# A chunked recurrence on the tensor engine: stacked 128-row operands, 128x128 key transposes, the inverse fed from the other half of the partitions

## The chip, the cores and the metric

One core of a Trainium2 chip runs the whole program. The metric is the device time in microseconds of one execution, as a median over runs. All times below are microseconds unless marked ns.

## What is computed

Two blocks of a network run one after the other on 512 tokens (and, in the first, 256 context tokens) of width 1024. Nearly all of it stays as it is. The part that changes is the recurrence in the first block, in fp32, with 8 heads of 64, in two directions (`reverse` for the second), first over the context, then over the tokens:

```python
def wkv_scan(state0, r, decay, kk, b, v, k, reverse):
    def step(S, inp):
        r_t, w_t, kk_t, b_t, v_t, k_t = inp
        sa = jnp.einsum("bhvk,bhk->bhv", S, kk_t)
        S = (S * w_t[:, :, None, :] - sa[..., None] * b_t[:, :, None, :]
             + v_t[..., None] * k_t[:, :, None, :])
        return S, jnp.einsum("bhvk,bhk->bhv", S, r_t)
    ...
for d in range(N_DIR):
    decay = jnp.exp(-DECAY_SCALE * jax.nn.sigmoid(lp["w0"][d] + jnp.tanh(w_lo) @ lp["w_up"][d]))
    a = jax.nn.sigmoid(lp["a0"][d] + a_lo @ lp["a_up"][d])
    k_d = k * (1 + (a - 1) * lp["k_a"])
    state, y = wkv_scan(init[d], rh, to_heads(decay), kk, kk * to_heads(a), vh, to_heads(k_d), reverse=(d == 1))
```

## The kernel before

The kernel is written engine by engine, with semaphores by hand; `done(name, d, count)` is a wait for one of them. Each engine executes its list in order.

The recurrence is cut into chunks of `L = 64` steps: `NCC = 4` chunks of context, then `NCX = 8` of tokens, `NC = 12` in all. The 8 heads lie as `NJ = 4` pairs: one head of a pair in partitions 0 to 63, the other in 64 to 127 (`HALVES`). The two directions are the scans d=0 and d=1. Each engine runs the loop `for n in range(-2, NC)` written out, in a pipeline: turn n prepares chunk q = n+2, inverts the triangular matrix of chunk m = n+1, and applies chunk n to the state.

TensorE's order in a turn (lines 994 to 1046): `state_in` (state and values into the updates), `nx`(2), `updates`, `dx`(2), `ada_parts` (a piece of an unrelated product, n = -1 to 6), `state_terms` (the change of the state), `nx`(3), `turned` d=0 (transposes of the keys), `dx`(3), `ada_select`, `turned` d=1, `results` (from n = 4), `nx`(4), `dx`(4), `nx`(5), `scores_b` of both, `dx`(5), `scores_k` d=0, `nx`(6), `scores_k` d=1, `dx`(6). `nx`(l) and `dx`(l) are the two products of level l of the inverse, for both directions; between them VectorE does `w_out`(l) (a mask on the result of `nx`), and after `dx` `x_out`(l) and `x_turned`(l) (an addition and a 32x32 transpose). All products but `ada_*` are 64x64 tiles: the head in the lower half of the partitions uses rows and columns 0 to 63, the other 64 to 127. `tiles` (line 786) issues 8 such calls, one per pair and half. Chunks of the context need 64 columns of scores, chunks of the tokens 128 (`n = 2L`).

Scores: `scores_b` makes `bank[d][0]` from the keys `bh` and `ktrt` (which holds `kt` and, for tokens, `rt`), `scores_k` makes `bank[d][1]` from `kh`. `scores_out` masks them into `nr` and `kr` (VectorE; ScalarE for `nr` of the context).

GpSimd makes the operands of chunk q (lines 1930 to 1963): `kt`, the undecayed `bh`, `bh` itself, `rt`, the undecayed `kh`, `kh`, each once per direction over 128 partitions and 256 elements. `bh` and `kh` have one buffer and wait for `turned`. ScalarE does `update_in` (the updates out of PSUM, twice per direction), `decay_exps`, the copy `ada_row`, `tok_out` (the transposed keys out of PSUM), `keys_in`, `first_result`, and for context chunks `scores_out`. VectorE does the running sums of the decays, the inverse's elementwise part, the new state (`state_out`), the masks, and `first_level`, `first_turned`, which begin the next inverse. SyncE's `load_paced` issues weight loads of 256 KB at marks of `nx_mm0` and `dx_mm0`.

Before the loop, `values_turned` makes `v_tok`, the values by token, copied from PSUM by VectorE.

Of the kernel before, what the change touches and what calls it, by code (L numbers as in the profile page):

```python
# [8 lines left out]
U32 = mybir.dt.uint32  # L9
# [20 lines left out]
L = 64  # L30
# [36 lines left out]
def constants():  # L67
# [15 lines left out]
    put("sel", np.stack([np.stack([(r // 64 == b) & (r % 32 == q) for q in range(2)], -1) for b in range(2)], 1))  # L83
# [15 lines left out]
    for name, a in (("maskw", maskw), ("masky1", masky1), ("masknr", masknr), ("maskkr", maskkr)):  # L99
        put(name, both(np.stack(a, 1)))  # L100
    reset = np.ones((NJ, L))
# [69 lines left out]
def two_blocks(nc, xT, ctxT, vec, con, band, w8, w11, lora, gup, outT):  # L171
    with ExitStack() as ctx:
# [109 lines left out]
        select = kcol("sel", 2, 2)  # L282
# [3 lines left out]
        masknr, maskkr = kcol("masknr", 2, 2 * L), kcol("maskkr", 2, 2 * L)  # L286
# [32 lines left out]
        v_tok = xa.take(NC, NJ, L)  # L319
        ada_row2 = xa.take(2, P)  # L320
        stat = xa.take(TT // P, 2 * NJ)
        AS, AV = Area(at_scan), Area(4 * TT)

        class Scan:
# [9 lines left out]
            def rest(self, d):  # L334
# [85 lines left out]
        per_scan = ("cum", "pe", "einv", "kt", "rt", "bh", "kd", "kh", "nr_mm", "nr", "kr_mm", "kr", "tok_mm", "tok",  # L420
# [4 lines left out]
        sem("unka")  # L425
# [53 lines left out]
        HALVES = (slice(0, HD), slice(HD, P))  # L479

# [104 lines left out]
        def _(pe):  # L585
# [264 lines left out]
            def scores_b(q, d):  # L850
# [3 lines left out]
                done("bh", d, q + 1)  # L854
                if isx:
                    done("rt", d, q - NCC + 1)
                done("nr", d, q)
                done("y_out", d, q - 2 - NCC + 1)
                if q > 0:
                    pe.wait_ge(s[("ada_row", "mod")[d]], (8, 1)[d] + min(q, 8))  # L860
                n = 2 * L if isx else L
                tiles(lambda j, r: bank[d][0][r, 2 * L * j:2 * L * j + n], lambda j, r: sc.bh[r, j, :],
                      lambda j, r: sc.ktrt[r, q % 3, j, 0:n]).then_inc(s[f"nr_mm{d}"], 1)

            def scores_k(q, d):

                sc = scans[d]
# [1962 lines left out]
```

## Time and profile before

| | us |
|---|---|
| median of 3 runs | 1653.68 |
| lowest and highest | 1644.59, 1656.62 |
| the profiled execution | 1650.05 |
| its span, first to last instruction | 1648.1 |

The profiled execution's span leaves 1.95 us of its time outside. The recurrence's loop lies between 259 and 554 us of the span. In the rows further down, a record is one instruction of an engine, "xN" counts records, "PE" is TensorE, "DVE" VectorE, "ACT" ScalarE, "POOL" GpSimd; a bracket gives the idle time of the engine before the row and what ended it. A duration of a TensorE record contains the way through the array, so that neighbours overlap; their distance from start to start is what one costs. "issue" is time in which the engine waited for nothing that the profile shows.

### The profile page before, as it was taken

To read this page: it belongs to the slowest core of one execution; us is meant where nothing else is said; L and a number is where in the kernel's file an instruction comes from. 1 tells how busy PE (TensorE), PEld (TensorE's weight loads), DVE (VectorE), ACT (ScalarE), POOL (GpSimd) and SP (SyncE) were. 2 spreads that over 40 slices of the span, in tenths; PEclk is the share of its full clock that TensorE was granted. 3 is DMA by queue.
4 is the path that set the end of the run, shared out by engine and by line. 5 is a ranking of instruction groups with operands and counts; after the bars stand their busy time and mean duration, and the time that the engine had idled before them with its cause. 6 is when DMAs were issued, how large, how long until landed. Compare 5 with 4: busy or idle time off the path is not lost.

```text
span 1648.1 us, 38284 instructions
## 1 busy us (share of the span) xinstructions
PE 1542.5 (94%) x16404; PEld 1295.0 (79%) x16404; DVE 884.6 (54%) x1417; ACT 572.5 (35%) x987; POOL 219.5 (13%) x230
## 2 busy tenths in 40 slices
PE   6899998999999798999999998999879999999997
PEld 3687876899999576877877887777768788888886
DVE  1624214565566536888887224766455555655222
ACT  3421344333322223444343223545644232323221
POOL 0000003233323010111111121000001111111111
PEclk8999997999999988999999998999989999999998
DMA  8242101233210121322222322222002232222321
GB/s 343 77 148 77 51 27 34 87 95 105 73 38 4 54 77 51 102 102 78 100 102 88 105 88 77 89 73 77 27 26 103 77 102 90 88 102 95 99 95 68
DMA packets 38756, 139.84 MB, mean 85 GB/s; under 512 B 3040, under 2 KB 3552, under 8 KB 38112
## 3 DMA queue, kind: packets, MB, share of 16 engines
q1 hardware_dynamic: 38480, 135.76, 24.1%
q8 instruction: 110, 1.80, 0.5%
q10 hardware_dynamic: 144, 2.10, 0.3%
q14 instruction: 22, 0.18, 0.0%
HBM read 135.75 MB, written 2.10 MB: 84 GB/s over the span
## 4 chain that ended last, share of the span: by engine, by line
PE 86%; DVE 7%; ACT 3%; DMA 1%; issue 1%; SPq 1%; POOL 0%; DVEq 0%; ACTq 0%
PE bank L653 61%; PE bank L786 12%; PE bank L663 2%; DMA arena<-w 1%; PE bank L973 1%; DVE ffn_sb L2477 1%; PE bank L914 1%; DVE w_in L2097 1%; PE bank L892 1%; SPq L509 1%; PE bank L894 1%; PE bank L1291 1%; PE bank L916 1%; ACT arena L1758 1%; PE bank L806 1%
## 5 line engine op out<-in xcount | busy, mean ns | idle before, releaser
L653 PE MATMUL bank<-hf_hi,w_up 128*128 128x512 f32 x1376 | 426.1, 391 | 0.0
L653 PEld LDWEIGHTS bank<-hf_hi,w_up 128*128 128x128 f32 x1376 | 259.9, 189 | 53.9
L653 PE MATMUL bank<-hf_lo,w_up 128*128 128x512 f32 x688 | 272.0, 395 | 4.3 <-DVE w_up L2097 4.3
L653 PE MATMUL bank<-act_hi,w_down 128*128 128x512 f32 x704 | 216.9, 389 | 0.0
L786 PE MATMUL bank<-arena 64*64 64x32 f32 (+2 forms) x4992 | 178.5, 226 | 10.6 <-POOL arena L1936 7.6
L786 PEld LDWEIGHTS bank<-arena 64*64 64x64 f32 x4992 | 172.0, 137 | 15.5 <-issue 11.2
L1409 ACT ACTIVATE w_up<-ring 128x1024 fp32r<-128x1024 f32 x88 | 93.0, 1058 | 217.5 <-PE bank L653 217.5
L2097 DVE TENSOR_TENSOR w_up<-ring,w_up 128x1024 fp32r<-128x1024 f32 x88 | 108.0, 1229 | 107.1 <-ACT w_up L1409 107.1
L653 PEld LDWEIGHTS bank<-hf_lo,w_up 128*128 128x128 f32 x688 | 129.9, 189 | 39.6 <-DVE w_up L2097 13.0
L2477 DVE SCALAR_TENSOR_TENSOR ffn_sb<-ffn_sb 128x512 f32<-128x512 f32 x176 | 151.5, 861 | 5.5
L653 PEld LDWEIGHTS bank<-act_hi,w_down 128*128 128x128 f32 x704 | 132.1, 188 | 27.7
L653 PE MATMUL bank<-act_lo,w_down 128*128 128x512 f32 x352 | 137.1, 389 | 1.4 <-DVE w_down L2103 1.4
L2097 DVE TENSOR_TENSOR w_in<-ring,w_in 128x1024 fp32r<-128x1024 f32 x48 | 58.6, 1223 | 139.1 <-ACT w_in L1409 138.8
L1994 POOL TENSOR_TENSOR act_lo<-ffn_sb,act_hi 128x512 f32 x44 | 72.9, 1656 | 444.3 <-ACT act_hi L1687 430.6
L653 PE MATMUL bank<-hx_hi,w_in 128*128 128x512 f32 x384 | 119.7, 393 | 0.0
L1409 ACT ACTIVATE w_in<-ring 128x1024 fp32r<-128x1024 f32 x48 | 50.4, 1055 | 139.5 <-PE bank L653 131.0
L653 PE MATMUL bank<-h_hi,w_in 128*128 128x512 f32 x320 | 98.8, 390 | 0.0
L2103 DVE TENSOR_TENSOR w_down<-ring,w_down 128x1408 fp32r<-128x1408 f32 x32 | 52.1, 1628 | 86.8 <-ACT w_down L1426 86.7
L1426 ACT ACTIVATE w_down<-ring 128x1408 fp32r<-128x1408 f32 x32 | 44.2, 1381 | 155.7 <-PE bank L653 155.7
L653 PEld LDWEIGHTS bank<-hx_hi,w_in 128*128 128x128 f32 x384 | 72.8, 190 | 15.0
L653 PE MATMUL bank<-hx_lo,w_in 128*128 128x512 f32 x192 | 75.8, 395 | 5.4 <-ACT arena L1484 3.6
L1936 POOL TENSOR_TENSOR arena<-arena 128x256 f32<-128x256 f32 x88 | 60.1, 708 | 135.4 <-ACT arena L1571 100.8
(307 smaller groups left out, 2318.3 us busy)
## 6 DMA issues: line engine op xcount, KB each, us to landing
ring<-w SPq DMA_DIRECT2D x76, 1024.0 KB, 4.9
ring<-w SPq DMA_DIRECT2D x32, 704.0 KB, 4.0
ring<-w SPq DMA_DIRECT2D x64, 256.0 KB, 2.9
arena<-w SPq DMA_DIRECT2D x2, 3072.0 KB, 22.8
x<-xT SPq DMA_DIRECT2D x1, 2048.0 KB, 11.9
arena<-w SPq DMA_DIRECT2D x2, 1024.0 KB, 19.2
x<-xT ACTq DMA_DIRECT2D x1, 2048.0 KB, 7.5
outT<-x SPq DMA_DIRECT2D x4, 512.0 KB, 2.7
```

What stands on the lines that cost most here:

```text
L509: sp.dma_start(to, ap).then_inc(s[f"slot_in{g % 2}"], 16)
L653: ins = mm(out, w[:, a, k, :], of_block(b, k0 + k), start=first and k == 0 and m == 0, stop=last and k == n - 1 and m == 2)
L663: ins = mm(out, w[:, a, k, :], of_block(b, k), start=k == 0 and m == 0, stop=k == KB - 1 and m == 2)
L786: last = mm(out(j, r), lhs(j, r), rhs(j, r), start=True, stop=True)
L806: mm(out[:, :], up[r, d, k, j, :], lowT[r, TC:TT], start=True, stop=True)
L1409: act_f(w[:, 0], slot_view(g)[:, at:at + blocks, :], ACT.Copy).then_inc(s["w_hi"], 1)
L1426: act_f(w_down[half][:, 0], slot_view(g, HALF), ACT.Copy).then_inc(s["w_hi"], 1)
L1936: nc.gpsimd.tensor_tensor(to, a, b, ALU.mult).then_inc(s[f"{name}{d}"], 1)
L1994: nc.gpsimd.tensor_tensor(act_lo[:, bass.ds(j, 1), :].rearrange("p a t -> p (a t)"), silu[u], act_hi[:, bass.ds(j, 1), :].rearrange("p a t ...
L2097: V.tensor_tensor(w[:, 1], slot_view(SLOT[name] + u)[:, c * KB:c * KB + KB, :], w[:, 0], ALU.subtract).then_inc(s["w_lo"], 1)
L2103: V.tensor_tensor(w[:, 1], slot_view(SLOT[name] + half, HALF), w[:, 0], ALU.subtract).then_inc(s["w_lo"], 1)
L2477: ins = V.scalar_tensor_tensor(to, pad[u][:, n // 3:n // 3 + GRID_H, n % 3:n % 3 + GRID_W], tap_w[u][:, n:n + 1], to, ALU.mult, ALU.add)
```

## The change

Updates and values share one array `values(d, n)` of 128 rows: for the head in one half of the partitions the values lie in that half and the updates are copied into the other half. The scores of `b` and `k` share `bk` and `nk` in the same way: a half of the partitions holds the scores of one kind for its own head, the other half those of the other kind. So `scores` issues four products per pair, two on the diagonal of the array and two across; `state_in` writes across, `state_terms` and `results` contract over 128 rows with 64 columns each, and the state is copied into `state_pad`, half of which is zero. `turned` is four 128x128 transposes per direction. `nx` reads its matrix from the slot of `nk` that holds it.

On ScalarE `update_out` copies the updates in two halves, `state_padded` comes in (two halves per direction, n from 4), `keys_in` runs one chunk ahead, and `scores_out` of the context goes to VectorE. On GpSimd the undecayed products of chunk q+1 are made at the end of turn q's work, and `bh`, `kh` in halves, each waiting for the one before. VectorE masks both kinds for one direction at a time, and `first_level` and the copies of `values_turned` are done in halves. `ada_parts` has 16 products of 256 columns in place of 32 of 128, and `ada_row` is copied 512 wide.

```diff
             def scores(q, d):
+                done("kt", d, q + 1)
+                done("bh", d, 2 * q + 2)
+                done("kh", d, 2 * q + 2)
...
+                for j in range(NJ):
+                    at = slice(2 * L * j, 2 * L * j + n)
+                    for e, r in enumerate(HALVES):
+                        mm(bank[d][e][r, at], sc.bk[r, j, e, :], sc.ktrt[r, q % 3, j, 0:n], start=True, stop=True)
+                    for e, r in enumerate(HALVES):
+                        last = mm(bank[d][e][across(r), at], sc.bk[r, j, 1 - e, :], sc.ktrt[r, q % 3, j, 0:n], start=True,
+                                  stop=True)
+                last.then_inc(s[f"nk_mm{d}"], 1)
             def turned(m, d):
-                for k, src in enumerate((sc.bh, sc.kh)):
-                    last = tiles(lambda j, r: bank[d][1][r, ...], lambda j, r: src[r, j, :], lambda j, r: ident[r, r])
+                for j in range(NJ):
+                    last = nc.tensor.transpose(bank[d][1][:, P * j:P * j + P], sc.bk[:, j].rearrange("p e t -> p (e t)"),
+                                               ident)
             def state_terms(n, d):
+                done("gu", d, 3 * n + 3)
                 for j in range(NJ):
-                    for r in HALVES:
-                        mm(out[r], sc.tok[r, 0, j, :], sc.gu[r, j, :], start=True, stop=False)
-                    for r in HALVES:
-                        last = mm(out[r], sc.tok[r, 1, j, :], v_in[r, j, :], start=False, stop=True)
+                    for e, r in enumerate(HALVES):
+                        last = mm(bank[d][3][r, L * j:L * j + L], sc.tok[:, j, e, :], uv[:, e, j, :], start=True, stop=True,
+                                  tile_position=(0, HD * e))
             def results(n, d):
+                done("Sp", d, 2 * (n - NCC) + 2)
...
+                    for e, r in enumerate(HALVES):
+                        mm(out[r], state_pad[d][:, e, j, :], sc.ktrt[:, n % 3, j, L:2 * L], start=True, stop=False,
+                           tile_position=(0, HD * e))
+                    for e, r in enumerate(HALVES):
+                        last = mm(out[r], uv[:, e, j, :], sc.nk[:, n % 2, e, j, L:2 * L], start=False, stop=True,
+                                  tile_position=(0, HD * e))
 # TensorE's order
                 if 0 <= m < NC - 1:
-                    turned(m, 0)
+                    for d in both:
+                        turned(m, d)
...
-                if 0 <= m < NC - 1:
-                    turned(m, 1)
...
                 if prep:
-                    for d in both:
-                        scores_b(q, d)
+                    scores(q, 0)
                 if inv: ... dx(m, d, 5)
                 if prep:
-                    scores_k(q, 0)
+                    scores(q, 1)
                 if inv: ... nx(m, d, 6)
-                if prep:
-                    scores_k(q, 1)
                 ... dx(m, d, 6)
 # ScalarE
+            def update_out(n, d):
+                done("gu_mm", d, 2 * n + 2)
...
+                for e, r in enumerate(HALVES):
+                    act_f(values(d, n)[r, 1 - e], four(bank[d][3], NJ * L, L)[r], ACT.Copy).then_inc(s[f"gu{d}"], 1)
+            def state_padded(n, d):
...
+                for e, r in enumerate(HALVES):
+                    act_f(state_pad[d][r, e], scans[d].S[r, n % 2], ACT.Copy).then_inc(s[f"Sp{d}"], 1)
+            keys_in(0)
             for n in range(-2, NC):
...
+                    for d in range(2):
+                        update_out(n, d)
+                if n >= NCC:
+                    for d in range(2):
+                        state_padded(n, d)
                 if q < NC:
                     decay_exps(q)
...
-                if q < NC:
-                    keys_in(q)
+                if q + 1 < NC:
+                    keys_in(q + 1)
...
-                if q < NCC:
-                    for d in range(2):
-                        scores_out(q, d)
 # GpSimd, after kt and rt of chunk q
                 for d, sc in enumerate(scans):
+                    done("einv", d, q + 1)
+                    done("tok_mm", d, q)
+                    for e, r in enumerate(HALVES):
+                        done("bh", d if e else 0, 2 * q + (e or 2 * d))
+                        times(sc.bk[r, :, 1 - e, :], gates[r, d, 1, place(d, q) // L], sc.cum[r], "bh", d)
+                done("bh", 1, 2 * q + 2)
                 for d, sc in enumerate(scans):
+                    for e, r in enumerate(HALVES):
+                        done("kh", d if e else 0, 2 * q + (e or 2 * d))
+                        times(sc.bk[r, :, e, :], keys_made(d, q)[r], sc.cum[r], "kh", d)
...
+                if q + 1 < NC:
+                    undecayed(q + 1)
 # VectorE
+            def scores_out(q, d):
+                done("nk_mm", d, q + 1)
+                for e in range(2):
+                    V.tensor_tensor(scans[d].nk[:, q % 2, e, :, 0:n], four(bank[d][e], 0, n, 2 * L),
+                                    over(masks[:, d, e, 0:n]), ALU.mult).then_inc(s[f"nk{d}"], 1)
 # VectorE's order from level 5 on
                 w_out(m, d, 5) of both
+                scores_out(q, 0)
                 x_out(m, d, 5) of both, x_turned(m, d, 5) of both
+                scores_out(q, 1)
                 w_out(m, d, 6) of both
+                first_level(q, d) of both
                 first_turned(q, d) of both, y_last(m, d) of both
```

## Rows read from the trace of the kernel before

**Rows 1.** The page, part 1: busy us (share of the span) and instructions

```profile
PE 1542.5 (94%) x16404; PEld 1295.0 (79%) x16404; DVE 884.6 (54%) x1417; ACT 572.5 (35%) x987; POOL 219.5 (13%) x230
```

**Rows 2.** Windows view by turn: stretch, length; busy PE, PEld, DVE, ACT, POOL; clock; DMA

```profile
270.86:294.01 23.15, 22.05 (x611) 20.93 (x611) 11.74 (x38) 7.01 (x20) 6.97 (x10) 0.83 0.30 94
294.01:316.74 22.73, 21.51 (x711) 20.64 (x709) 13.09 (x41) 7.94 (x23) 6.97 (x10) 1.00 0.32 97
411.48:436.55 25.07, 25.07 (x807) 24.59 (x805) 14.89 (x43) 7.70 (x23) 8.22 (x12) 1.00 0.28 88
485.80:508.44 22.64, 22.64 (x711) 22.46 (x708) 15.66 (x44) 6.91 (x20) 8.21 (x12) 1.00 0.02 4
531.02:553.53 22.51, 22.01 (x710) 21.18 (x706) 11.29 (x35) 2.68 (x7) 0.00 (x0) 1.00 0.02 4
```

**Rows 3.** Timeline of TensorE in n=6: start, us, engine, line, shape, records

```profile
443.22 1.07 PE L786 MATMUL bank<-arena 64*64 64x32 f32 x32
444.12 1.13 PE L786 MATMUL bank<-k_,arena 64*64 64x64 f32 x32
445.08 1.07 PE L786 MATMUL bank<-arena 64*64 64x32 f32 x32
446.09 0.43 PE L591 MATMUL bank<-k_,x 128*32 128x2 f32 x32
```

**Rows 4.** Timeline of TensorE after the loop: other tile shapes

```profile
1121.25 2.05 PE L1153 MATMUL bank<-arena 128*64 128x64 f32 x32 [0.52 <-ACT arena L1845]
1153.24 1.47 PE L1262 MATMUL bank<-k_,arena 128*128 128x128 f32 x12
1166.45 1.09 PE L1278 MATMUL bank<-arena 128*64 128x128 f32 x16
```

**Rows 5.** Groups of TensorE with shapes apart: busy us, mean ns of one

```profile
L786 PE MATMUL bank<-arena 64*64 64x128 f32 x512 | 32.8, 272 | 0.0
```

**Rows 6.** Groups of lines in turn n=8: copy of the updates, product `bh`

```profile
L1560 ACT ACTIVATE arena<-bank 128x256 f32<-128x256 f32 x4 | 1.5, 384 | 11.7 <-PE bank L894 10.6 <-PE bank L786 1.0
L1950 POOL TENSOR_TENSOR arena<-arena 128x256 f32<-128x256 f32 x2 | 1.5, 728 | 3.6 <-PE bank L786 3.6
```

**Rows 7.** Timeline of ScalarE and GpSimd at the loop's start

```profile
260.90 1.28 ACT L1571 ACT_TABLE_LOAD   x1 [0.48 <-DVE arena L2214]
263.63 2.74 ACT L1601 ACTIVATE arena<-arena,v 128x64 f32<-128x64 f32 x8
264.05 1.41 POOL L1950 TENSOR_TENSOR arena<-arena 128x256 f32<-128x256 f32 x2
265.54 1.40 POOL L1936 TENSOR_TENSOR arena<-arena 128x256 f32<-128x256 f32 x2
```

**Rows 8.** Timeline of GpSimd in n=8: the first product `kt`

```profile
488.80 1.33 POOL L1936 TENSOR_TENSOR arena<-arena 128x256 f32<-128x256 f32 x2 [11.02 <-ACT arena L1571]
```

**Rows 9.** Timeline of TensorE in n=10, which makes no scores

```profile
540.82 5.53 PE L786 MATMUL bank<-arena 64*64 64x32 f32 x160
```

**Rows 10.** Timeline of VectorE at the end of n=8

```profile
501.37 0.69 DVE L2263 TENSOR_TENSOR arena<-bank,k_ 128x512 f32<-128x512 f32 x1 [0.61 <-PE bank L786]
502.24 0.69 DVE L2263 TENSOR_TENSOR arena<-bank,k_ 128x512 f32<-128x512 f32 x1 [0.18 <-PE bank L786]
502.85 0.59 DVE L2227 TENSOR_TENSOR arena<-bank,arena 128x128 f32<-128x128 f32 x2
503.36 0.76 DVE L2234 STREAM_TRANSPOSE arena<-arena 128x256 f32<-128x256 f32 x2
504.04 0.69 DVE L2249 COPY_PREDICATED arena<-k_,arena 128x128 f32<-128x128 uint32 x2
504.55 0.70 DVE L2220 TENSOR_TENSOR arena<-bank,k_ 128x128 f32<-128x128 f32 x2
```

**Rows 11.** Timeline of TensorE in n=0: a stall named issue

```profile
313.31 0.90 PE L786 MATMUL bank<-arena 64*64 64x32 f32 x24 [0.73 <-issue]
```

More of the change, by code:

```diff
@@ L98, in constants @@
         maskkr.append(np.concatenate([before, upto], 1))
-    for name, a in (("maskw", maskw), ("masky1", masky1), ("masknr", masknr), ("maskkr", maskkr)):
+    for name, a in (("maskw", maskw), ("masky1", masky1)):
         put(name, both(np.stack(a, 1)))
+    put("masks", np.concatenate([np.stack([np.stack((kr, nr)[::1 - 2 * half], 1) for nr, kr in zip(masknr, maskkr)], 1)
+                                 for half in range(2)]))
     reset = np.ones((NJ, L))
@@ L348, in two_blocks @@
             sc.rest(d)
+        state_pad = [gates[:, d, 1, 0:2] for d in range(2)]
         unka = AS.take(NJ)
@@ L479, in two_blocks, with head, across, values @@
         HALVES = (slice(0, HD), slice(HD, P))
+        def head(r):
+            return r.start // HD
+        def across(r):
+            return HALVES[1 - head(r)]
+        def values(d, n):
+            c = place(d, n) // L
+            return v_c[:, c] if c < NCC else v_x[:, c - NCC]
+        def keys_made(d, q):
+            return gates[:, d, 0, place(d, q - 1) // L] if q else scans[d].tok[:, 0:2].rearrange("p j e t -> p (j e) t")
+        def met(n):
+            return NCC - 1 - n if n < NCC else 2 * NCC + NCX - 1 - n
         bank = [banks[0:4], banks[4:8]]
@@ L1626, in _ @@
                         first_result(n, d)
-                if q < NCC:
-                    for d in range(2):
-                        scores_out(q, d)
             for d in range(2):
@@ L1939, in _, with undecayed @@
             pool.wait_ge(s["gate"], 2 * NJ)
+            def undecayed(q):
+                for d in range(2):
+                    at, a, kd = place(d, q), gates[:, d, 1, place(d, q) // L], keys_made(d, q)
+                    done("kd", d, q + 1)
+                    steps.do(nc.gpsimd.tensor_tensor(a, a, kk[:, :, at:at + L], ALU.mult))
+                    steps.do(nc.gpsimd.tensor_tensor(kd, kd, kT[:, :, at:at + L], ALU.mult))
+            undecayed(0)
             for n in range(-2, NC - 2):
@@ L2323, in _ @@
                         w_out(m, d, 5)
-                if prep and q >= NCC:
-                    for d in both:
-                        scores_out(q, d, 0)
+                if prep:
+                    scores_out(q, 0)
                 if inv:
@@ L2332, in _ @@
                 if prep:
-                    for d in both:
-                        first_level(q, d)
+                    scores_out(q, 1)
                 if inv:
@@ L2339, in _ @@
                     for d in both:
+                        first_level(q, d)
+                    for d in both:
                         first_turned(q, d)
-                    scores_out(q, 0, 1)
                 if inv:
@@ L2344, in _ @@
                         y_last(m, d)
-                if prep:
-                    scores_out(q, 1, 1)
             for j in range(NJ):
```

175 lines of the change are left out of this document (69 added, 106 removed).

## The prediction

> **What bounds the kernel now.** I read the page first: TensorE is busy 94% of the span [rows 1]. Then the windows view, cut at the start of `nx(m, d=0, l=2)` of each turn of the loop `for n in range(-2, NC)` (the stretch the change touches, 259 to 554 us) [rows 2]. A turn takes 22.6 to 25.1 us; in n=8 (485.80 to 508.44) TensorE is busy all 22.64 us, VectorE 15.66, ScalarE 6.91, GpSimd 8.21. So TensorE bounds the loop, and removing its work pays until another engine's answer comes too late. The clock is 1.00 (2.4 GHz) from n=0 on; in n=-1 it is 0.83 on average.
>
> Then the timeline, for prices. A call `mm` on fp32 leaves two records, and the two halves of the partitions run side by side: 32 records of `nx` (32 columns) start at 443.22 and the next group, 32 records of 64 columns, 0.90 later, the one after it 0.96 later [rows 3]. So 16 calls cost 0.93 us at 32 or 64 columns: 0.058 per pair of records. At 128 columns a record costs 0.109: twelve 128x128 transposes take 1.47 with a tail of 0.27 [rows 4]; these are one record per call. A pair of 64-row calls at 128 columns costs about the same: the 512 records of the scores with `n = 2L` are busy 32.8 us, 1.03 for each group of 8 calls with its tail [rows 5]; group follows group in 8 x 0.109 + 0.03 = 0.90, so 16 calls cost 1.80.
>
> **The change, TensorE.** Per turn n=8, both directions:
> - `turned`: 32 calls, 1.87, become 8 transposes of 128x128 at 0.109: 0.87. Gain 1.0.
> - `state_terms`: 32 calls, 1.87, become 16 with all 128 rows and 64 columns. `results`: 48 calls, 2.80, become 32 of that kind. The trace has no such pair at 64 columns. Nearest rows: 32 records on one column half cost 2.05, 0.058 each; 16 records on alternating halves at 128 columns take 1.09, half the 0.109 each that the transposes pay [rows 4]. So column halves run side by side, and 16 calls cost 0.93: gains 0.94 and 0.93. Other end: no overlap, 1.87 and 3.73.
> - `scores`: 32 calls at 128 columns, 3.60, stay 32 calls but use four quarters of the array (two on the diagonal, two across). The trace shows two row halves at once, two column halves at once, and four column strips at once (32 records of `narrow` in 0.43 [rows 3]), never rows and columns together. Ends: four at a time, 1.80, or two, 3.60. I take four, since strips as narrow as 32 already share rows. Gain 1.8. With 64 columns (q<4): 1.87 to 0.93.
> - `state_in`, `updates`, `nx`, `dx`, `ada_parts`, `ada_select` keep their column work: 16 calls of 256 columns for 32 of 128. The wider `ada_row` copy (512 columns for 256) is 0.2 on ScalarE, which is idle two thirds of a turn [rows 2]. SyncE's paced loads are issued by marks of `nx` and `dx`; the last mark of a turn is still followed by `state_in`, `nx`, `updates` and `dx`, 4.7 us, before `ada_parts`, and the DMA share of 0.31 [rows 2] would be 0.36: no cost.
> - New: six changes between 64-row, 128-row and 128x128 shapes per turn. A price: the group at 445.08 lasts 1.01 to the first `narrow`, against 0.90 for its like before [rows 3]: 0.10 each, 0.6.
>
> The Trainium skill ("TensorEngine Tiling (Array Packing)", Key Properties) says that changing the tiling mode drains TensorE. The 0.10 agrees with a short drain; if it lasted a whole tail of 0.27, the 60-odd changes of the loop would give back some 10 us, estimated from these rows.
>
> Sum for n=8: 22.64 - 1.0 - 0.94 - 0.93 - 1.8 + 0.6 = 18.6, of which 0.45 is waits as now.
>
> **What comes late then.** I laid out one turn, from t=0 at `nx(2)`.
> - ScalarE: `update_out` is four half-partition activations instead of two, `state_padded` four more, all ahead of `decay_exps`. Each lasts 0.38, and independent ones follow in about 0.33 (eight in 2.74) [rows 6, 7]. `kt` on GpSimd starts 3.0 after t=0 now (488.80 against 485.80) [rows 2, 8]; six more activations make it 4.8.
> - GpSimd: `kt`, `rt` four times 0.67, then `bk` in eight half-partition products, each waiting for the one before. A full product lasts 0.73 [rows 6], and after a wait for GpSimd's own work the next starts 0.08 later (264.05 + 1.41 to 265.54) [rows 7]. Half the partitions may cost half (0.36) or the same; I take 0.80 with the wait, since elements per partition are the same. From 7.5: `kh` of d=0 at 12.3, of d=1 at 13.9. GpSimd is busy 12 of 20 us; only its order makes it late.
> - TensorE reaches `scores(q,0)` at 12.1 (dx2 ends 2.8, state terms 3.8, nx3, turned 5.85, dx3, results 8.8, then nx4, dx4, nx5 unfilled; five unfilled groups took 5.53 in the last turn but one, 1.11 each for 0.93 [rows 9]). It waits 0.3 for GpSimd.
> - VectorE: the masks of q=0 and q=1 now stand two and two, the second pair ahead of `w_out(6)`. After `scores(q,0)` VectorE has two masks (0.61 from one to the next instruction, 1.2), x5 twice 0.5, transposes 0.7, two masks 1.2, `w_out(6)` 0.3 [rows 10]: 3.9 in a row. TensorE meanwhile has dx5 0.93, scores 0.9, nx6 0.93: 2.75. So dx6 waits about 1.3. `first_level` becomes four predicated copies for two (a pair takes 0.69 [rows 10]): 0.5 more, behind `w_out(6)`, under `state_in`.
>
> So a turn is 18.6 + 0.3 + 1.3 = 20.2, and 2.45 of the 4.0 arrive; VectorE, with 16.2 of 20.2, gives the rest back. With `ada_parts` (n=4 to 6) GpSimd's start waits for `turned`, TensorE is 2.3 later: 22.3 against 25.1, 2.8 each. Without `results` (n=2, 3) 20.2 of 22.5: 2.3 each. With 64-column scores (n=0, 1), where `scores_out` moves from ScalarE to VectorE (masks 0.3 each): 18.9 against 21.0, n=0's 22.73 less its stalls named "issue" such as the 0.73 of [rows 11]: 2.1 each. n=-1: 1.6 (1.0 and 0.9, less waits). n=10 makes no scores and no `turned`: its waits eat all but 0.9. n=11: `results` waits for eight activations rather than four: loses 0.7.
>
> **The start loses.** `keys_in(0)` now stands ahead of the first exponentials: 8 activations, 2.74, push the table load from 260.90 to 263.1 [rows 7]. The exponentials end at 266; GpSimd does the undecayed products under that, then `kt` twice, and from 266.3 eight half products at 0.8: `kh` of d=1 at 272.5. `scores(0,1)` follows with 0.85 at the low clock, then masks, `first_level` and `first_turned` of both directions, 2.3 of VectorE: the first `nx` at about 275.8 instead of 270.86 [rows 2]: 4.9 lost. `values_turned` is copied in twelve halves; VectorE idles over 2 us there between pairs, so nothing.
>
> **Sum.** -4.9 + 1.6 + 2 x 2.1 + 2 x 2.3 + 3 x 2.8 + 3 x 2.45 + 0.9 - 0.7 = 21.4 us. The profiled execution took 1650.05: 1628.6. It lies 3.6 below the median 1653.68 of the runs shown, so a median would be 1632 by the same offset; I say **1630**. After the loop nothing differs.
>
> **Rivals.**
> 1. The forecast, 0.60: 1630, its own range 1620 to 1639 (0.8 us a turn).
> 2. Scores run two at a time, 0.15. Each 128-column turn pays 1.2 net (the 1.8, less a part of the 1.3 wait), eight of them, and 0.4 for three others: 1641. For it: nothing shows rows and columns shared at once. Against: each alone is.
> 3. GpSimd ends last, 0.10: at c = 1.1 us for a half product with its hand-over, instead of 0.80, `kh` of d=1 ends at 16.3, and behind it stand scores 0.9, masks 1.2, `w_out` 0.3, dx6 0.95, `state_in` 1.87 and their tails. The turn is then about 12.7 + 8c, 21.5: 1645.
> 4. The same chain so dear that the kernel gets slower, 0.04. The place is `bk` on GpSimd, the price c; from c = 1.25 turn n=8 is at today's 22.64, from about 1.35 (the start then loses 9) the kernel loses over 1%, and 1.5 gives 1677. Against: 0.73 is the longest full product of the loop, its hand-over 0.08.
> 5. Column halves do not overlap at 64 columns, 0.03: `state_terms` gains nothing, `results` costs 0.93 more, turn 23 with the waits, and the start is lost: 1660. The Trainium skill ("TensorE: Matmul & The Clock Gate", Part 3) lets a weight load overlap a running matmul only when the row group differs, which would give this time; the 1.09 for 16 records of [rows 4] speaks against it.
> 6. Halves on GpSimd cost 0.4 and stalls named "issue" shrink with 15% fewer instructions, 0.05: 1619.
> 7. The clock falls to 1.2 GHz in the new waits, 0.03: 18 us of work doubled in places, over 1700. Against: a stall of 0.73 in n=0 left the clock at 1.00 [rows 2, 11]; those of 1.3 are longer.
>
> The range that leaves out 2 in 10 runs from 1617 to 1649. Under 1% (16.5 us) no measurement here tells from none: faster is below 1637: 0.85 of the first, a third of the second, the sixth: 0.60; slower (above 1670) 0.07; the rest 0.33.
>
> **What would show it.** Right: turns of n=8 near 20.2; 16 calls of `state_terms` in 0.95; eight transposes in 0.9; the scores of one direction in 0.9 (two at a time: 1.8); a TensorE wait of about 1.3 before dx6 put down to VectorE's mask line; first `nx` near 276. Wrong: TensorE waiting for GpSimd by more than 1 us at `scores`, shape changes dearer than 0.2, or a granted clock under 1.00 after n=0.

## The result, and the profile after

The changed kernel takes 1641.62 us (median of 9 runs, 1637.61 to 1645.89) against 1651.87 for the kernel before on the same chip (9 runs, 1644.49 to 1656.62): ratio 0.995, 95% interval 0.9929 to 0.9972. That is 10 us and within 1%; the forecast was 21. The profiled execution of the changed kernel took 1639.88, 10.2 below the profiled one of before; its span is 1637.5. The page, part 1 (busy us, share of the span, instructions), beside [rows 1]:

```profile
PE 1508.7 (92%) x14924; PEld 1253.6 (77%) x14924; DVE 901.9 (55%) x1455; ACT 593.2 (36%) x1035; POOL 257.0 (16%) x280
```

TensorE's busy time fell by 34 us, and the time by 10. Where the rest went is read from the windows view cut at the first `nx` of each turn, as in [rows 2] (stretch and length; busy PE, PEld, DVE, ACT, POOL; granted clock; DMA). Shown are n=-1, 0, 5, 8, 9, and last n=10 and 11 up to the first output sum:

```profile
276.77:298.48 21.71, 20.72 (x520) 17.64 (x521) 13.36 (x42) 6.34 (x18) 9.90 (x14) 0.81 0.35 99
298.48:321.03 22.55, 22.07 (x583) 20.44 (x581) 15.07 (x46) 8.13 (x23) 9.88 (x14) 0.81 0.34 98
...
407.34:430.43 23.09, 21.96 (x642) 20.18 (x645) 15.78 (x46) 10.30 (x29) 11.54 (x16) 0.96 0.31 95
...
476.13:498.61 22.48, 20.77 (x585) 19.86 (x585) 16.51 (x47) 9.19 (x27) 11.17 (x16) 0.92 0.02 4
498.61:519.91 21.30, 19.18 (x584) 18.22 (x585) 16.29 (x47) 6.55 (x19) 8.39 (x12) 1.00 0.01 3
519.91:544.12 24.21, 20.72 (x608) 19.55 (x609) 11.56 (x37) 7.30 (x20) 0.00 (x0) 0.94 0.01 3
```

Two things are new beside [rows 2]: TensorE is idle 1.7 to 2.1 us in n=8 and n=9 (22.48 against 20.77, 21.30 against 19.18; before, none in n=8), and the clock is under 1.00 in n=0, 1, 5 to 8 and the last stretch, where before it stayed at 1.00 from n=0 on. n=8 and n=9 do the same TensorE work; n=9 at a clock of 1.00 is 1.2 us shorter.

The timeline (start, us, engine, line, operation, records, idle time before it and what ended it) at the loop's start, in n=8 and in n=9. L1953 is GpSimd's `kt`, `rt` and `bk`, L1962 and L1963 its undecayed products, L1575 `update_out`, L1583 `state_padded`, L1593 the exponential `pe`, L2284 `first_level`, L808 `nx` and `dx`, L889 and L891 the scores:

```profile
261.32 0.72 POOL L1962 TENSOR_TENSOR arena<-arena 128x256 f32<-128x256 f32 x1 [32.89 <-ACT arena L1616]
264.29 7.83 POOL L1953 TENSOR_TENSOR arena<-arena 128x256 f32<-128x256 f32 x10 [0.20 <-ACT arena L1593]
274.12 2.12 DVE L2284 COPY_PREDICATED arena<-k_,arena 64x128 f32<-64x128 uint32 x4
276.77 1.49 PE L808 MATMUL bank<-arena 64*64 64x32 f32 x24 [3.38 <-DVE arena L2291]
...
477.78 1.58 ACT L1575 ACTIVATE x<-bank 64x256 f32<-64x256 f32 x4 [1.40 <-PE bank L808]
479.39 1.73 ACT L1583 ACTIVATE arena<-arena 64x256 f32<-64x256 f32 x4
481.14 0.42 ACT L1593 ACTIVATE arena<-arena 128x256 f32<-128x256 f32 x1
481.64 2.61 POOL L1953 TENSOR_TENSOR arena<-arena 128x256 f32<-128x256 f32 x4 [9.20 <-ACT arena L1593]
484.47 1.53 POOL L1953 TENSOR_TENSOR arena<-arena 64x256 f32<-64x256 f32 x2 [0.22 <-issue]
486.17 4.72 POOL L1953 TENSOR_TENSOR arena<-arena 64x256 f32<-64x256 f32 x6 [0.17 <-POOL arena L1953]
495.67 1.81 DVE L2284 COPY_PREDICATED arena<-k_,arena 64x128 f32<-64x128 uint32 x4
...
508.64 4.73 POOL L1953 TENSOR_TENSOR arena<-arena 64x256 f32<-64x256 f32 x6 [0.17 <-POOL arena L1953]
511.97 0.33 PE L889 MATMUL bank<-arena 64*64 64x128 f32 x2 [0.81 <-issue]
```

In n=8 (t=0 at 476.13) `kt` starts at t+5.5, against t+3.0 before [rows 8]. The eight half products run from t+8.3 to t+14.8. Those of d=0 are all done two products (1.6 us) earlier, at 489.29, and `scores(q,0)` begins at 489.50. TensorE had been free since 488.68. The profile puts this wait of 0.82 down to "issue", as it does the same wait of 0.83 in n=7 and of 0.81 in n=9. But by the same count GpSimd's last product of d=0 ends at 467.98 in n=7 and at 511.76 in n=9, and the scores begin 0.21 later all three times (468.19, 489.50, 511.97), so it is the wait for GpSimd.

The turns side by side, in us from first `nx` to first `nx`. "Whole bk" and "second fill" are experiments told below:

| turn | forecast gain | before | after | whole bk | second fill |
|---|---|---|---|---|---|
| n=-1 | 1.6 | 23.16 | 21.71 | 20.60 | 21.73 |
| n=0, 1 | 4.2 | 44.82 | 44.19 | 43.20 | 41.23 |
| n=2, 3 | 4.6 | 45.91 | 42.00 | 41.43 | 43.60 |
| n=4 to 6 | 8.4 | 77.44 | 69.41 | 69.24 | 69.12 |
| n=7 to 9 | 7.35 | 68.84 | 65.84 | 60.96 | 63.96 |
| n=10, 11 | 0.2 | 23.09 | 24.21 | 23.12 | 26.81 |
| sum | 26.4 | 283.3 | 267.4 | 258.5 | 266.4 |

The start, from the end of the last bonus sum to the first `nx`, went from 11.36 (259.50 to 270.86) to 18.01 (258.76 to 276.77). So 15.9 us are gained in the turns and 6.65 lost at the start, 9.2 in all; forecast were 26.4 and 4.9. To be explained are 10.5 us of the turns, most of it in n=7 to 9 (4.35), n=0 and 1 (3.6) and n=10 and 11 (1.3), and 1.75 of the start.

From the first output sum to the end of the span, where no edit below changes the code, the traces of this case take from 1087.8 to 1094.1 us. So the kernels below are also compared by what lies between the last bonus sum and the first output sum, here called the loop time: 294.6 us before, 285.4 in the changed kernel.

### The profile page after: what moved, and what is told of

Same layout as the page of the kernel before. It is cut to its first block, busy times and chain, and to the rows that moved or that the text cites. A ratio compares the mean times of both kernels' runs of the same rounds, so it can differ in the third digit from the quotient of the medians.

```text
span 1637.5 us, 35535 instructions
## 1 busy us (share of the span) xinstructions
PE 1508.7 (92%) x14924; PEld 1253.6 (77%) x14924; DVE 901.9 (55%) x1455; ACT 593.2 (36%) x1035; POOL 257.0 (16%) x280
## 4 chain that ended last, share of the span: by engine, by line
PE 76%; DVE 14%; ACT 4%; issue 3%; DMA 1%; SPq 1%; POOL 0%; DVEq 0%; ACTq 0%; POOLq 0%
PE bank L675 55%; PE bank L808 7%; DVE ffn_sb L2508 5%; PE bank L685 2%; DMA arena<-w 1%; DVE arena L2297 1%; PE bank L620 1%; DVE w_up L2128 1%; ACT w_up L1415 1%; PE bank L889 1%; DVE w_in L2128 1%; SPq L531 1%; PE bank L900 1%; PE bank L934 1%; PE bank L1297 1%
## 5 line engine op out<-in xcount | busy, mean ns | idle before, releaser
L808 PE MATMUL bank<-arena 64*64 64x32 f32 (+1 forms) x4224 | 152.5, 225 | 15.7 <-DVE arena L2254 9.4
L808 PEld LDWEIGHTS bank<-arena 64*64 64x64 f32 x4224 | 142.1, 141 | 24.9 <-DVE arena L2254 10.6
L1953 POOL TENSOR_TENSOR arena<-arena 64x256 f32<-64x256 f32 (+1 forms) x136 | 96.7, 719 | 120.0 <-ACT arena L1593 97.3
```

Source lines behind the costliest of these rows:

```text
L808: last = mm(out(j, r), lhs(j, r), rhs(j, r), start=True, stop=True)
L1953: nc.gpsimd.tensor_tensor(to, a, b, ALU.mult).then_inc(s[f"{name}{d}"], 1)
```

## Experiments

**Theory.** GpSimd's half products, begun late behind ScalarE's half copies, come too late for the scores; TensorE waits, and VectorE's row of masks, copies and transposes starts that much later. **Rivals.** The clock, which falls behind such waits, costs the time; or VectorE's row alone sets the turn, so that an earlier GpSimd brings nothing. The edits are shown shortened.

### GpSimd earlier, in two ways

On ScalarE:

```
 if q < NC: decay_exps(q)
+if n >= NCC: for d in range(2): state_padded(n, d)   # was ahead of decay_exps
```

> Edit: on ScalarE state_padded (four half-partition activations, 1.7 us a turn) goes behind decay_exps instead of ahead of it. GpSimd theory: kt starts 1.6 us earlier in n=4 to 9 (t+3.9 for t+5.5 in n=8), all eight half products of bk end 1.6 earlier, the TensorE waits of 0.82 ahead of scores(q,0) in n=7 to 9 go, and VectorE's masks start that much earlier: about 0.8 a turn in n=7 to 9, 1 to 2 more where the clock no longer falls: 1637 to 1639 (ratio 0.991 to 0.993). Rival, VectorE alone sets the turn: the 0.82 reappears ahead of dx(l=6) or of nx(l=2), time as the changed kernel, ratio 0.995. Rival, the wait moves to results: state_padded ends later by the six activations of decay_exps (2.0 us), and TensorE waits for it in results by 0.5 a turn or more: ratio 0.996 or above.

Median 1636.6 (1631.05 to 1643.98, 7 runs), ratio 0.9913, interval 0.9883 to 0.9943: as the theory expected, but not told apart from the changed kernel by the time alone. GpSimd's timeline in n=8 (479.87 to 500.34), and the windows of n=8 and n=9:

```profile
483.72 3.01 POOL L1953 TENSOR_TENSOR arena<-arena 128x256 f32<-128x256 f32 x4 [8.76 <-ACT arena L1593]
```
```profile
479.87:500.34 20.47, 19.16 (x597) 18.28 (x595) 16.29 (x46) 9.35 (x27) 11.60 (x16) 0.99 0.02 4
500.34:520.69 20.35, 19.04 (x585) 18.16 (x585) 16.35 (x47) 6.45 (x19) 8.81 (x12) 1.00 0.02 4
```

`kt` starts at t+3.9, the wait ahead of the scores is gone, and these two turns take 20.4 for 22.48 and 21.30. Elsewhere part of it was lost: n=-1 took 23.40 for 21.71, at a mean clock of 0.65, and the loop time is 284.0.

The other way moves the split by halves from `bk`, which the scores wait for, to `undecayed`, which GpSimd does one chunk ahead:

```
-for d, r: times(sc.bk[r, :, 1 - e, :], gates[r, ...], sc.cum[r]); times(sc.bk[r, :, e, :], keys_made(d, q)[r], sc.cum[r])
+for d: times(sc.bk, made(d, q), sc.cum.unsqueeze(2).broadcast_to([P, NJ, 2, L]), "bh", d)
 # undecayed(q + 1): four half products a direction write made(d, q + 1), keys and updates already in bk's layout
```

> Edit: the split by halves moves from bk (eight half-partition products, 0.80 us each with their hand-over, between kt and scores) to undecayed, which GpSimd does for the next chunk behind them: undecayed becomes eight half products for four whole ones, bk two whole products of 512 columns (an estimate of 1.46 us each from 0.73 for 256 columns). GpSimd theory: bk of d=1 ends 3.4 us earlier after kt, TensorE waits for GpSimd no more ahead of scores in n=0 and n=7 to 9 (0.5 to 0.83 each), time 1636 to 1639 (ratio 0.990 to 0.993), like the edit that moves state_padded. Rival, VectorE alone sets the turn: ratio 0.995. Start: GpSimd's work from the keys to the end of bk is 10.7 us as now (6.4 + 1.4 + 2.9 against 2.8 + 1.4 + 6.4), so the first nx stays near 276.8.

Median 1630.66 (1623.86 to 1633.13, 6 runs), ratio 0.9871, interval 0.9841 to 0.990, which does not touch that of the changed kernel (0.9929 to 0.9972). GpSimd in n=8 (473.67 to 493.99), L1958 being `kt`, `rt` and `bk`; and the windows of n=0 and n=8:

```profile
479.23 2.62 POOL L1958 TENSOR_TENSOR arena<-arena 128x256 f32<-128x256 f32 x4 [8.94 <-issue]
482.07 2.50 POOL L1958 TENSOR_TENSOR arena<-arena 128x512 f32<-128x512 f32 x2 [0.22 <-issue]
484.65 0.72 POOL L1968 TENSOR_TENSOR arena<-arena 64x256 f32<-64x256 f32 x1
```
```profile
299.48:320.14 20.66, 18.77 (x587) 16.83 (x583) 14.68 (x46) 8.13 (x23) 9.51 (x12) 1.00 0.35 107
473.67:493.99 20.32, 19.01 (x585) 18.12 (x585) 16.31 (x47) 9.20 (x27) 10.79 (x14) 1.00 0.02 4
```

`bk` is done 2.5 us after it begins instead of 6.4: a whole product of 512 columns takes 1.25, two half products of 256 columns 1.6. GpSimd is busy about as long as before (10.79 us in n=8 for 11.17); what differs is the order, with the halves now behind `bk`. n=7 to 9 take 20.32 each, the wait ahead of the scores is gone there, and the sum of the turns falls by 8.8 (the loop time is 276.5). The gain is larger than I had expected (3 to 6 us), and the rival that VectorE alone sets the turn falls.

### The clock

In the changed kernel the granted clock lies at 0.50, the level of 1.2 GHz, from 312 to 323 us and in five stretches of 3.4 us up to 544.5. Three of the six, the windows cut a little wider than each (length; busy PE; clock; DMA):

```profile
312.00:323.00 11.00, 11.00 (x266) 0.53 0.35 103
489.50:493.50 4.00, 4.00 (x87) 0.57 0.01 4
541.00:544.50 3.50, 2.94 (x52) 0.51 0.00 0
```

Each follows a TensorE wait: 0.48 us at 311.4, 0.92 at 337, 1.12 at 426, 0.54 at 450.3, 0.82 at 488.7, 1.85 at 538.5. But the waits of 1.12 in n=2, 3 and 4 left it at 1.00. To see what it costs, TensorE got idle work in the waits, in pairs of one product on each half of the partitions:

```
+def fill(out, count): for i in range(count): for r in HALVES: mm(out[across(r), 0:P], ident[r, r], ident[r, :])
+fill(bank[0][3], 4)     # ahead of scores(q, 0)
+fill(bank[0][3], 8)     # ahead of dx(l=6)
+fill(bank[0][1], 14)    # ahead of the last turn's results
```

> Edit: idle products of the identity (not used by anything) on TensorE in its waits of the loop: 4 pairs of 64-row calls of 128 columns (about 0.45 us) ahead of scores(q,0), 8 pairs (0.9 us) ahead of dx(l=6), 14 pairs ahead of the results of the last turn. Clock theory: the changed kernel's records show the granted clock at 0.50 between 312.0 and 323.0 us and in five shorter stretches of some 4 us up to 544.5, 27 us in all, each behind a TensorE wait of 0.5 to 1.9 us, and 27 us at half the clock are up to 13.7 us of TensorE's work lost. With the waits filled the clock stays at 1.00 from 290 us on and the time falls by 8 to 12 us, to 1630 to 1634 (ratio to the kernel before 0.987 to 0.989). Rival, the waits themselves: VectorE's and GpSimd's chains set the turns, so TensorE's slower clock was hidden in waits that it would have had anyway: the clock comes back to 1.00, and the time stays at 1640 to 1644 (ratio 0.994 to 0.996), the fill costing what it saves.

Median 1637.1 (6 runs), ratio 0.9916, interval 0.9889 to 0.9943: between the two expectations. The clock stayed at 1.00 from n=0 on but for two stretches, and the sum of the turns was 266.7, only 0.7 less. But the fill had been put at half its length: 40 pairs took 8.7 us in a later run, 0.22 each, so four pairs take 0.9, and in n=1 to 6 they stood ahead of scores that did not wait. These turns took 3.3 longer together. A second fill has the four in n=7 to 9 alone:

> Edit: the changed kernel with idle products of the identity on TensorE only where it waited: 8 pairs (about 0.9 us) ahead of dx(l=6) from n=0 on, 4 pairs (0.45) ahead of scores(q,0) in n=7 to 9 alone, 14 pairs ahead of the results of the last turn. The earlier fill also ran 4 pairs where no wait stood (n=1 to 6), and its turns n=3 and 4 were 22.82 and 23.27 us for 20.86 and 22.67. Clock theory: the stretches at a granted clock of 0.50 go as they did there, the fill now costs nothing, and each stretch of some 4 us gives back about 1.2 (turn n=8 with such a stretch 22.48, n=9 without one 21.31): eight of them, 7 to 9 us, ratio to the kernel before 0.989 to 0.991. Rival, the waits are the loss and the clock was hidden in them: ratio 0.993 to 0.995.

Median 1640.05 (6 runs), ratio 0.9935, interval 0.9911 to 0.9959: the clock theory's 7 to 9 us did not come, and the ratio is the rival's. Windows of n=0, 1, 8, 9 and of the last two turns:

```profile
299.96:320.94 20.98, 19.74 (x611) 17.98 (x613) 15.15 (x46) 7.76 (x23) 9.88 (x14) 1.00 0.32 105
320.94:341.19 20.25, 19.89 (x624) 18.03 (x623) 15.18 (x45) 8.13 (x23) 9.92 (x14) 1.00 0.35 107
...
475.22:496.55 21.33, 21.02 (x633) 20.04 (x633) 16.31 (x47) 9.20 (x27) 11.19 (x16) 1.00 0.02 4
496.55:517.87 21.32, 21.02 (x633) 20.04 (x634) 16.31 (x47) 6.56 (x19) 8.39 (x12) 1.00 0.02 4
517.87:544.68 26.81, 25.35 (x665) 24.12 (x665) 11.56 (x37) 7.39 (x20) 0.00 (x0) 0.87 0.02 4
```

At 1.00, n=0 and 1 are 3.0 us shorter than in the changed kernel and n=8 is 1.15 shorter; n=9, which had its full clock anyway, is the same. So the wait for GpSimd costs a turn that runs at full clock 1.0 (21.3 for 20.3), whatever TensorE does meanwhile. The last two turns took 26.81 for 24.21. The first fill, with the same 14 pairs, took 24.10 there at a clock of 1.00, so the lower clock here, 0.87, is part of the loss. A third fill has 7 pairs there:

> Edit: as the second fill (idle products ahead of dx(l=6) from n=0 on and ahead of scores(q,0) in n=7 to 9), with 7 pairs ahead of the last turn's results for 14. There the 14 pairs lasted longer than the wait: turns n=10 and 11 up to the output sums 26.81 us for 24.21. Clock theory: without that loss the loop from the first nx to the output sums takes 263.5 to 264.5 (267.35 in the changed kernel, 266.44 with the second fill), 3 us or so from the clock and no more: ratio to the kernel before 0.991 to 0.993. Rival, clock worth nothing: loop 266 or more, ratio 0.994 or above.

Median 1636.51 (8 runs), ratio 0.9927, interval 0.990 to 0.9954; the sum of the turns is 264.8, 2.6 less than in the changed kernel. The last two turns, with the clock at 1.00, take 23.1 for 24.21:

```profile
519.24:542.38 23.14, 21.00 (x636) 19.78 (x637) 11.59 (x37) 7.31 (x20) 0.00 (x0) 1.00 0.01 4
```

The clock thus costs 3 us in n=0 and 1 and about 1.1 in n=8 and in the last turns, some 5 in these; but the fills gave part of it back elsewhere (n=2 and 3 took 1.4 to 1.6 longer, with a low stretch in one of them each time), and by the time alone none of the three fills is told from the changed kernel. Over all turns the three gained 0.7, 0.9 and 2.6 us.

### VectorE's row

```
 x_turned(m, d, 5)
+for d in both: w_out(m, d, 6)
 scores_out(q, 1)
-for d in both: w_out(m, d, 6)
```

> Edit: on VectorE w_out(l=6) of both directions goes ahead of scores_out(q,1). Chain theory: from the first mask of scores(q,0) to first_turned VectorE has no idle time but 0.24 us (n=8), and nx(l=2) of the next turn waits for first_turned; so the wait of 1.12 ahead of dx(l=6) goes but comes back as one of 0.7 to 1.2 ahead of nx(l=2): gain under 3 us, ratio 0.993 or above. Rival, the wait ahead of dx(l=6) is the loss itself: ten waits of 1.1 us go, 8 to 11 us: ratio 0.988 to 0.990.

Median 1648.99 (12 runs), ratio 0.9986, interval 0.9963 to 1.0008, which only just touches that of the changed kernel; the loop time is 293.9 for 285.4. TensorE at the start of the last but one turn, and the window of n=9:

```profile
532.54 2.77 PE L808 MATMUL bank<-arena 64*64 64x32 f32 x54 [1.65 <-DVE arena L2275]
```
```profile
510.76:532.54 21.78, 19.20 (x584) 18.36 (x585) 17.04 (x47) 6.56 (x18) 8.59 (x12) 1.00 0.02 4
```

The wait of 1.12 ahead of `dx(l=6)` is gone from n=2 on, and one of 0.9 to 1.65 stands ahead of most `nx(l=2)`: VectorE has the same things to do, and the next `nx` waits for the last of them, `y_last`. The rival, 8 to 11 us from the wait itself, falls. That the kernel would lose had not been expected: n=9, at full clock, is 0.5 longer, and n=6 and n=8, each with a stretch at 0.50, over 26 us long. Next, `first_level` cheaper, on the kernel with whole products. The kernel leaves out the first level of the inverse and so computes something else; it serves only to price the copies:

```
-for e, r in enumerate(HALVES): V.copy_predicated(late[r], mask[r], sc.nk[:, q % 2, 1 - e, :, 0:L]...[r])
+V.copy_predicated(late, mask, zeros)
```

> Edit, on the kernel with whole products of bk: first_level as one predicated copy of 128 rows for each direction instead of two of 64 rows, and of zeros: the first level of the inverse is left out. Chain theory: VectorE's row from the first mask to first_turned sets the turn there (n=8: 487.20 to 493.66 without a gap, and nx(l=2) waits behind it); two copies of 0.44 us less shorten each of the turns n=0 to 9 by 0.7 to 0.9 (20.32 to 19.5) and the start by 0.9 to 1.4: 8 to 10 us below the kernel with whole bk products, ratio 0.981 to 0.983. Rival, only the wait ahead of nx(l=2) (0.4 us of start-to-start in n=6) was due to it: 2 to 4 us below, ratio 0.985 to 0.986.

Median 1624.26 (5 runs), ratio 0.9843, interval 0.982 to 0.9867, 4.6 us below the kernel with whole products by the ratios, whose intervals overlap. VectorE behind `scores(q,0)` in n=8 (467.63 to 487.54), and that window:

```profile
481.33 1.29 DVE L2299 TENSOR_TENSOR arena<-bank,k_ 128x512 f32<-128x512 f32 x2 [0.65 <-PE bank L896]
...
485.18 0.71 DVE L2286 COPY_PREDICATED arena<-k_ 128x128 f32<-128x128 uint32 x2
485.70 0.78 DVE L2293 STREAM_TRANSPOSE arena<-arena 128x256 f32<-128x256 f32 x2
```
```profile
467.63:487.54 19.91, 18.78 (x592) 17.92 (x589) 15.16 (x44) 9.20 (x26) 10.79 (x14) 1.00 0.01 4
```

Two copies of 128 rows take 0.71, four of 64 rows 1.81. The row is 1.1 shorter and the turn 0.4: the wait ahead of `nx(l=2)` is gone, that of 1.12 ahead of `dx(l=6)` stays. By the ratio the gain is nearer the rival's 2 to 4 us than the theory's 8 to 10. The trace shows more: the start is 2.3 shorter and the turns up to n=9 7.0 together, and 3.0 of it were lost in the last two turns, which took 26.15 for 23.12 at a clock of 0.87 (the loop time is 270.3 for 276.5). Last, the scores and their masks earlier in the turn, together with the early start told below:

```
 nx(m, d, 4); +scores(q, 0); dx(m, d, 4); +scores(q, 1); nx(m, d, 5); dx(m, d, 5)   # TensorE
+scores_out(q, 0); x_out, x_turned (4); +first_level(q, 0); w_out (5); +scores_out(q, 1); ...   # VectorE
```

> Edits: as the early start, and scores(q,0) goes behind nx(l=4), scores(q,1) behind dx(l=4), with VectorE's masks, first_level and ScalarE's first_result moved to match. Chain theory: VectorE is busy 16.3 us of a turn of 20.3, but 9.2 of them stand behind dx(l=4) against 7.4 of TensorE; with the masks ahead the wait of 1.12 before dx(l=6) and that before nx(l=2) go: turns n=7 to 9 of 19.3 to 19.8, 5 to 8 us below the early start. Rival: nx and dx of levels 4 to 6 then stand alone, and unfilled groups cost 1.11 for 0.93, with masks between them on VectorE: turns of 20.3 or more, no gain or a loss.

Median 1663.61 (6 runs), ratio 1.0081, interval 1.006 to 1.0102: the worst of all; the chain theory's expectation failed and its rival's, no gain or a loss, held. The window of n=8:

```profile
499.90:524.02 24.12, 21.59 (x588) 20.64 (x588) 16.92 (x46) 9.22 (x26) 11.21 (x14) 0.85 0.01 3
```

TensorE now waits three times in the second half of the turn (1.48, 0.47 and 0.58 us from 514.6 on), for `w_out`, `x_out` and `w_out`, ahead of which VectorE now has copies and masks; and the clock lies at 0.50 for 7 to 10 us of each turn. How much of the loss is the waits and how much the clock is not separated. The scores had been the work that covered these answers.

### The start

```
+keys of chunk 0, d=0: on ScalarE after the fifth gate, undecayed products on GpSimd right then
+undecayed, kt and bk of chunk 0, d=1: on VectorE
+state_padded behind decay_exps; fill(bank[0][3], 40) ahead of the first scores, fill(bank[0][3], 20) ahead of the first nx
```

> Edits, on the kernel with whole products of bk: state_padded behind decay_exps; the keys of chunk 0 of the forward direction made on ScalarE in its wait after the fifth gate, their undecayed products on GpSimd then, those of the backward direction with its kt and bk of chunk 0 on VectorE; 40 pairs of idle products on TensorE ahead of the first scores and 20 ahead of the first nx. From the last bonus sum to the first nx the kernel before took 11.4 us, the changed one 18.0. Expected: 10 to 12 here, since GpSimd has 2.7 us left to do ahead of the first scores instead of 10.7; and the clock at 1.00 already in n=-1, whose turn goes from 20.6 to 19 or less. Together 7 to 10 us below the kernel with whole bk products: ratio 0.981 to 0.983. Rival: the exponentials' table load and VectorE's first_level keep the start at 14 or more, and the idle products do not lift the clock: ratio 0.985 or above.

Median 1624.16 (1622.31 to 1632.38, 6 runs), ratio 0.9856, interval 0.9832 to 0.9881: 2.5 us below the kernel with whole products, where 7 to 10 were expected, and with the intervals overlapping, as the rival had it. In the trace the loop time is 269.9 for 276.5, so 6.6 are gained there. From the bonus sums to the first `nx`, then n=-1 and n=0, and two parts of n=0 (these with PE alone):

```profile
261.04:275.60 14.56, 13.73 (x301) 13.76 (x301) 9.95 (x19) 7.61 (x21) 7.64 (x10) 1.00 0.02 3
275.60:292.88 17.28, 16.63 (x529) 14.95 (x527) 13.38 (x42) 6.34 (x18) 9.54 (x12) 1.00 0.41 126
292.88:315.66 22.78, 22.50 (x587) 20.93 (x584) 15.08 (x46) 8.13 (x23) 9.53 (x12) 0.78 0.33 96
...
296.00:305.70 9.70, 9.70 (x268) 1.00 0.32 90
305.80:316.00 10.20, 10.20 (x244) 0.50 0.43 128
```

The start takes 14.6 for 18.0, and n=-1, at a clock of 1.00 from its first record, 17.3 for 20.6. In n=0 the clock fell to 0.50 at 305.8 without a wait: TensorE had been busy for all of the 9.7 us before. So the waits are not all that makes it fall. The 40 pairs lasted to 270.6, past the end of `bk` at 267.7, so over 2 us of the start are the fill's own. With 26 and 18 pairs, and the fills of the loop:

> Edits: as the early start, with 26 pairs ahead of the first scores for 40 and 18 ahead of the first nx for 20, and the fills ahead of dx(l=6) from n=0 on (8 pairs) and ahead of the last results (7 pairs). In the early start the 40 pairs lasted 8.7 us, to 270.6, while bk of both directions was there at 267.8; so the first nx comes 2.8 to 3.2 us earlier, 11.5 from the last bonus sum for 14.6. Clock theory: the two stretches at 0.50 in n=0 and n=1 (13.7 us in all, turn n=0 22.78 for 20.66) go, 2 to 4 us. Together 1618 to 1621, ratio 0.980 to 0.983. Rival, the clock is worth nothing in the loop: 1621 to 1622, ratio 0.983 to 0.984.

```profile
260.12:272.33 12.21, 10.76 (x242) 10.55 (x241) 10.66 (x19) 7.61 (x21) 7.05 (x10) 1.00 0.01 3
272.33:289.60 17.27, 16.61 (x521) 14.92 (x521) 13.38 (x42) 6.59 (x19) 10.21 (x13) 1.00 0.42 125
289.60:309.73 20.13, 19.29 (x611) 17.67 (x613) 14.67 (x46) 7.89 (x23) 9.50 (x12) 1.00 0.35 105
```

The start is 12.2, and the clock stays at 1.00 up to 518 us. Median 1624.1 (1619.77 to 1627.45, 6 runs), ratio 0.9843, interval 0.9808 to 0.9877: no less than the early start, where 1618 to 1621 was expected, though its start is 2.3 and its n=0 2.7 shorter. Other turns took longer than there: n=2 0.9, n=4 1.3, the last two 1.5. So the turns sum to 255.9 us for 255.4: a clock at 1.00 through nearly all of the loop, fills included, gained nothing over all turns. The loop time is 268.1 for 269.9, and behind it, where the code is the same, this trace took 4.1 more. The intervals of both kernels lie below that of the changed one: by the ratios they are 24 to 26 us faster than the kernel before and 16 to 18 faster than the changed one.

## Why the prediction was off

**Prices on TensorE: right.** In n=9, groups of TensorE (busy with tails, mean ns of one, idle time before and what ended it; L2254 is `w_out`, L2275 `y_last`):

```profile
L808 PE MATMUL bank<-arena 64*64 64x32 f32 x320 | 11.2, 220 | 1.3 <-DVE arena L2254 1.1 <-DVE arena L2275 0.2
L889 PE MATMUL bank<-arena 64*64 64x128 f32 x32 | 2.2, 273 | 0.8 <-issue 0.8
L949 PE MATMUL bank<-arena 128*64 128x64 f32 x32 | 2.0, 225 | 0.0
L934 PE MATMUL bank<-x,arena 128*64 128x64 f32 x32 | 1.2, 225 | 0.0
L900 PE MATMUL bank<-k_,arena 128*128 128x128 f32 x8 | 1.1, 280 | 0.0
```

`state_terms` and `turned` follow each other in 0.52 and 0.49 per direction, `results` in 0.98, and the scores of one direction at 128 columns take 0.84 to 0.9, so four tiles do run at once; rivals 2 and 5 fall. The Trainium skill ("TensorE: Matmul & The Clock Gate", Part 3) lets a weight load overlap a running matmul only in another row group; the 0.52 for 16 records on two column halves of the same 128 rows shows overlap within one, and the measurement decides. From one shape to another it is 0.15 us from the last start to the next, between groups of one shape 0.02 to 0.07, so a change costs about the 0.10 that was put. Waits counted the same way, from the last start before to the first start behind and less the usual 0.05, make up the turn n=9: 18.6 of work as forecast (with the small waits of before), 1.0 ahead of `scores(q,0)`, 1.3 ahead of `dx(l=6)`, 0.35 ahead of `nx(l=2)`, 21.25 for a measured 21.3. (The idle times in the rows are 0.2 shorter each, since the tail of the last matmul counts as busy.)

**The step that failed: "It waits 0.3 for GpSimd".** It waits 1.0, by the same count, and a full-clock turn is 21.3 instead of 20.2. The term was mis-sized at its front, not in the product: c is 0.79 (4.72 for six) where 0.80 was put, and half the partitions save nothing: 0.72 for 64 rows and for 128. The Trainium skill ("GPSIMD Engine Reference", 2. Architecture) says that each of GpSimd's cores owns sixteen fixed partitions, from which half of them would leave cores idle and save no time; the row agrees. But the four copies of `update_out` take 1.58 and the four of `state_padded` 1.73, 0.41 each where the 0.33 of [rows 7] was used, which is that of small independent activations; `kt` starts at t+5.5 for 4.8, and `bk` at 8.3 for 7.5. The edit that moves `state_padded` away, and the one that shortens `bk`, each bring the late turns to 20.3 or 20.4. Of the 10.5 us missing in the turns, 8.8 come back when GpSimd's order is all that is changed: 4.9 of them in n=7 to 9 (1.0 a turn for the wait; n=7 and n=8 also had the lower clock) and about 1 each in n=-1, in n=0 and 1 and in the last two. With whole products the turn is 18.6 + 1.3 + 0.35, measured 20.32: the forecast's 20.2 is then met by luck, because its 0.3 for GpSimd stands for the 0.35 at `nx(l=2)` that it did not have. Rival 3's turn of 21.5 is near the measured one by luck too: it wanted c = 1.1.

**The wait ahead of `dx(l=6)`: right,** 1.3, put down to VectorE. That `first_level` costs 0.5 more and lies under `state_in` was wrong: it costs 1.1 more (1.81 against the 0.69 of [rows 10]), and the next `nx` waits 0.35; the cheaper copy gave 0.4 a turn.

**The clock: a rival at 0.03 that came true in part.** That "a stall of 0.73 in n=0 left the clock at 1.00" was no evidence for the next one: a wait of 0.48 in n=0 came before the longest low stretch. It cost far less than the over 1700 of that rival, since it fell for 3.4 us at a time and once for 10: 3.0 of the 3.6 missing in n=0 and 1, and most of the 1.3 in n=10 and 11. Of the forecast's own signs of being wrong, a clock under 1.00 after n=0 came, and the wait for GpSimd stood at the bound of 1.

**The start: right in kind, 1.75 too small.** The first `nx` at 276.77 is 18.0 behind the last bonus sum. GpSimd's row ends as forecast (272.1 for 272.5), but the last bonus sum was 0.7 earlier than before, so against it the row ends 0.4 later. From its end to the first `nx` 4.65 us pass where 3.3 were put. `first_level` at this place takes 2.12, and with masks and turning VectorE needs 3.4 behind the second scores where 2.3 stood.

**What stays open.** Why the clock falls behind one wait of 1.1 us and not behind the next, and sometimes behind none; and why the fills, which mostly hold it, give most of that back in other turns (stalls named "issue" of 0.4 to 1.2 move about between kernels).

## What to carry to other kernels

Before an operation on half the partitions is put into a chain that another engine waits for, count it at the price of a whole one, and move the split to where nothing waits: here the same GpSimd work cost 6.4 us or 2.5 ahead of the scores by its place alone, and with it the change gained some 20 us for 10. Cheaper work on the engine that is the bound pays only until the next engine's last answer, so lay out each engine's row behind that answer too. Work that looks like a burden between dependent steps, as the scores were, can be what hides their answers: taking them away from there cost some 40 us, with the clock that fell in the new waits.

## What had not been expected of the hardware

- Four 64x64 tiles on fp32 run at once, rows and columns shared: 32 calls of 128 columns in 1.7 to 1.8, for 3.6 on two.
- A predicated copy of 64 rows takes 0.44 us, two of 128 rows 0.71 together; a half-partition activation in a chain 0.41. Beside 0.69 for two copies and 0.38 for an activation of 128 rows [rows 6, 10], neither gets cheaper by fewer rows.
- TensorE's granted clock fell from 2.4 to 1.2 GHz behind single waits of 0.5 to 1.1 us in turns in which TensorE was busy more than 90%, and in the early start with no wait in the 9.7 us before. Idle products of the identity in the waits mostly kept it up; with idle products ahead of the loop n=-1 took 17.3 us at 1.00, and 20.6, begun at 0.50, in the kernel with whole products, which has none.
